# Weight loads ahead of the states' wait, and sixteen gate/up units inside the output projection stage

### What does this kernel compute?

```python
u = x * (1 + sc1) + sh1
z = u @ w_in                       # pool | q | f | i | out_gate | gate_A | gate_B
y_pool, new_buf = pool_mixer(z_pool, pool_buf, start, w_pool_grp, pool_scale)
y_hgrn, new_s = hgrn2_mixer(z_q, z_f, z_i, z_og, hgrn_s, lb, hgrn_norm_w)   # 8 heads
merged = sigmoid(z_ga) * (y_pool @ w_a) + sigmoid(z_gb) * (y_hgrn @ w_b)
x = layer_norm(ALPHA * x + g1 * (merged @ w_out), ln1_g, ln1_b)
h = x * (1 + sc2) + sh2
ffn = (silu(h @ w_gate) * (h @ w_up)) @ w_down
x = layer_norm(ALPHA * x + g2 * ffn, ln2_g, ln2_b)
```

### Which lines change?

- SyncE, heads: after a head's state load it issues units up to the first unit of the head after next (`q`, h + 2) instead of the second unit of the next head (`v`, h + 1), so three more units are issued ahead of the next wait for states.
- Gate/up: the 110 units of work get an order `FO`. The first 16 (weight units 0 to 3 on tiles 0 to 3) are issued inside the output projection stage, at the steps that `FSTEP` names: four at steps 19, 22, 27, 30, twelve from step 40 on. They use PSUM banks 2 and 3, and from step 40 on also 0 and 1; the projections therefore have two banks instead of four, and the LayerNorm's two row sums share bank 4.
- The activations `AT` lie in pieces per (weight unit, tile), so that the early ones don't overlap XR; the SiLU tiles `TF` are two instead of four. Casts and loads of gate/up units 2 to 6 move to other steps.

```diff
+        FO = [(u, ti) for ti in range(2) for u in range(2)] + [(0, 2), (1, 2)]
+        FO += [(u, ti) for u in (2, 3) for ti in range(3)] + [(u, 3) for u in range(4)] + [(u, 4) for u in range(4)]
+        FSTEP = {}
+        for f, o in enumerate((19, 22, 27, 30, 40, 40, 41, 42, 43, 44, 45, 46, 47, 48, 49, 50)):
+            FSTEP.setdefault(o, []).append(f)
+        NEARLY = 16
+        FSET = [1] * 4 + [f % 2 for f in range(4, NEARLY)]
+        FO += [(u, ti) for u in range(4, 22) for ti in range(5)]
+        FSET += [f % 4 for f in range(NEARLY, 110)]
...
 TensorE
+            def gate_up(f):
+                u, ti = FO[f]
+                c0, n = TILES[ti]
+                unit_ready(UI[("gu", u)])
+                if FPREV[f] is not None:
+                    e.wait_ge(s["at"], FPREV[f] + 1)
+                if u < 4:
+                    e.wait_ge(s["ht"], 8 * ti + 8)
+                wv = wslot(UI[("gu", u)])
+                b0 = 2 * FSET[f]
+                mm8(PS[b0][:, :n], v3(wv[:, 0:1024], 8), 0, HT, c0, n, s["ff"])
+                mm8(PS[b0 + 1][:, :n], v3(wv[:, 1024:2048], 8), 0, HT, c0, n, s["ff"])
...
-            for o in range(max(steps) + 1):
+            for o in range(51):
                 if o < 40:
...
-                    if o >= 4:
-                        e.wait_ge(s["xo"], o - 3)
-                    mm8(PS[o % 4][:, :n], v3(wslot(UI[("wo", j // 2)]), 8), (j % 2) * 128, MRG, c0, n, s["out"])
+                    if o >= 2:
+                        e.wait_ge(s["xo"], o - 1)
+                    mm8(PS[o % 2][:, :n], v3(wslot(UI[("wo", j // 2)]), 8), (j % 2) * 128, MRG, c0, n, s["out"])
                 for part in steps.get(o, []):
                     ln_part(0, part)
-            e.wait_ge(s["ht"], 40)
+                if o == 40:
+                    e.wait_ge(s["xo"], 40)
+                for f in FSTEP.get(o, []):
+                    gate_up(f)
             e.wait_ge(s["lnx"], 20)
...
+            for f in range(NEARLY, 110):
+                gate_up(f)
...
 ScalarE
+            def gate(f):
+                n = TILES[FO[f][1]][1]
+                e.wait_ge(s["ff"], 2 * f + 1)
+                if f >= 2:
+                    e.wait_ge(s["at"], f - 1)
+                e.activation(out=TF[f % 2][:, :n], in_=PS[2 * FSET[f]][:, :n], func=AF.Silu).then_inc(s["fs"], 1)
...
 VectorE
+            def gate_mul(f):
+                u, ti = FO[f]
+                n = TILES[ti][1]
+                e.wait_ge(s["fs"], f + 1)
+                e.wait_ge(s["ff"], 2 * f + 2)
+                TT(AT[u][ti], TF[f % 2][:, :n], PS[2 * FSET[f] + 1][:, :n], ALU.mult).then_inc(s["at"], 1)
+
             steps = ln_steps(0, "dve")
-            for o in range(max(steps) + 1):
+            for o in range(51):
                 if o < 40:
                     evict(0, o)
                 for part in steps.get(o, []):
                     ln_part(0, part)
+                for f in FSTEP.get(o, []):
+                    gate_mul(f)
...
 SyncE
-                load_to(UI[("v", h + 1)] if h < 7 else UI[("pool", 1)])
+                load_to(UI[("q", h + 2)] if h < 6 else (UI[("pool", 0)] if h == 6 else UI[("ma", 0)]))
+            head_out(7)
             load_to(UI[("mb", 1)])
-            head_out(7)
```

More of the change, by code:

```diff
@@ L152, in build_nc @@
         TS1 = carve_at(x2_off + 12288 + 8192, 1024, F32)
[L154 to L166, removed]
+        late_off = yhg_off + 64 * 1024
+        AT, S_off = [], late_off + 12 * 1024
+        for u in range(22):
+            row = []
+            for ti in range(4):
+                if u >= 6:
+                    off = yhg_off + (16 * ti + u - 6) * 1024
+                elif u >= 4:
+                    off = late_off + (4 + 2 * ti + u - 4) * 1024
+                elif ti == 3:
+                    off = late_off + u * 1024
+                else:
+                    off = x2_off + (4 * ti + u) * 1024
+                row.append(carve_at(off, 512, BF16))
+            row.append(carve_at(S_off + u * 256, 128, BF16))
+            AT.append(row)
+        spare_off = S_off + 22 * 256
+        assert spare_off + 3 * 1024 <= x2_off
+        tf_off = x2_off + 12288 + 8192 + 4096
+        TF = [carve_at(tf_off + i * 2048, 512, F32) for i in range(2)]
+        WD = [carve_at(x2_off + 12288 + i * 2816, 1408, BF16) for i in range(4)]
+        f_end = tf_off + 5 * 1024
+        WD += [carve_at(ut_off + i * 2816, 1408, BF16) for i in range(12)]
+        XD = [carve_at(wbf_off, 4096, F32), carve_at(wbf_off + 16384, 4096, F32)]
+        XD += [carve_at(yhg_off + i * 16384, 4096 if i < 2 else 1024, F32) for i in range(3)]
         XD = [v3(a, 8) for a in XD]
-        RBD = [TF[i // 2].bitcast(BF16)[:, (i % 2) * 512:(i % 2 + 1) * 512] for i in range(8)]
+        RBD = [carve_at(tf_off + i * 1024, 512, BF16) for i in range(5)] + [carve_at(spare_off + i * 1024, 512, BF16) for i in range(3)]
         assert max(h_end, m_end, f_end, x2_off + 12288 + 8192 + 4096) <= ARENA_F * 4, (h_end, m_end, f_end)
@@ L282, in build_nc @@
             freed[UI[("wo", u)]] = ("out", 40)
-        for u in range(22):
-            freed[UI[("gu", u)]] = ("ff", 2 * 5 * (u + 1))
+        FO = [(u, ti) for ti in range(2) for u in range(2)] + [(0, 2), (1, 2)]
[7 more added lines that the diff above has]
+        FSET += [f % 4 for f in range(NEARLY, 110)]
+        FPREV, before = [], {}
+        for f in range(110):
+            FPREV.append(before.get(FSET[f]))
+            before[FSET[f]] = f
+            freed[UI[("gu", FO[f][0])]] = ("ff", 2 * f + 2)
         names = ["cst", "sml", "ctl", "bad", "wpl", "setup", "sct", "wpgc", "co", "mod", "modt", "modx", "cast", "xi0", "xi1", "u", "us",
@@ L518, in ln_part @@
                         for tt in range(nt):
-                            i = e.matmul(PS[4 + z_][:, tt:tt + 1], lhsT=ring_[2 * (m % 4) + z_][:, tt * 128:(tt + 1) * 128], rhs=ONESB[:, 0:1], start=k == 0 and tt == 0, stop=k == 7 and tt == nt - 1)
+                            i = e.matmul(PS[4][:, 4 * z_ + tt:4 * z_ + tt + 1], lhsT=ring_[2 * (m % 4) + z_][:, tt * 128:(tt + 1) * 128], rhs=ONESB[:, 0:1], start=k == 0 and z_ == 0 and tt == 0, stop=k == 7 and z_ == 1 and tt == nt - 1)
                     i.then_inc(s["lns"], 1)
@@ L564, in _ @@
                         wv = v3(WD[2 * j + kc // 11], 11)
-                        i = e.matmul(PS[d % 4][:, :n], lhsT=wv[:, kc % 11, :], rhs=AT[ti][:, kc, :], start=kc == 0, stop=kc == 21)
+                        i = e.matmul(PS[d % 4][:, :n], lhsT=wv[:, kc % 11, :], rhs=AT[kc][ti], start=kc == 0, stop=kc == 21)
                     i.then_inc(s["dn"], 1)
@@ L731, in _ @@
                     cast_to(UI[("gu", o // 2 - 1)])
[L732 to L735, removed]
+                if o == 39:
+                    cast_to(UI[("gu", 3)])
+                if o in (41, 43):
+                    cast_to(UI[("gu", o // 2 - 16)])
+                for f in FSTEP.get(o, []):
+                    gate(f)
+            for f in range(NEARLY, 110):
+                gate(f)
+                if FO[f][1] == 2:
+                    u = FO[f][0]
                     cast_to(UI[("gu", u + 4)] if u < 18 else UI[("wd", u - 18)])
[L737 to L740, removed]
             e.wait_ge(s["at"], 110)
@@ L1014, in ln_part @@
                     seq_wait()
-                    STT(var, PS[5][:, 0:nt], 1.0 / 1024, msq, ALU.mult, ALU.subtract).then_inc(s["lnv"], 1)
+                    STT(var, PS[4][:, 4:4 + nt], 1.0 / 1024, msq, ALU.mult, ALU.subtract).then_inc(s["lnv"], 1)
                     e.wait_ge(s["lnv"], c + 1)
@@ L1070, in evict @@
                 if ti < 4:
-                    STT(X[:, j, :n], PS[o % 4][:, :n], mcol(pk + j), X[:, j, :n], ALU.mult, ALU.add).then_inc(sem, 1)
+                    STT(X[:, j, :n], PS[o % (4 if which else 2)][:, :n], mcol(pk + j), X[:, j, :n], ALU.mult, ALU.add).then_inc(sem, 1)
                 else:
@@ L1075, in evict @@
                         e.wait_ge(sem, o)
-                    seq(TT(s3(t_), s3(PS[o % 4][:, 0:128]), mrow(pk + j), ALU.mult))
+                    seq(TT(s3(t_), s3(PS[o % (4 if which else 2)][:, 0:128]), mrow(pk + j), ALU.mult))
                     seq_wait()
@@ L1088, in _ @@
                     ln_part(0, part)
[L1090 to L1097, removed]
+                for f in FSTEP.get(o, []):
+                    gate_mul(f)
+            for f in range(NEARLY, 110):
+                if FO[f] == (6, 0):
+                    e.wait_ge(s["xsp"], 16 * 5)
+                gate_mul(f)
             steps = ln_steps(1, "dve")
@@ L1224, in _ @@
             load_xr(2)
-            load_to(UI[("gu", 2)])
+            load_to(UI[("gu", 4)])
             for ti in range(5):
+                if ti >= 3:
+                    load_to(UI[("gu", ti + 2)])
                 spill(ti)
```

### Where does the old version spend its time?

How to read it: one execution, slowest core, us unless ns; L and a number is a source line. 1 busy time by engine, 2 the same in 40 slices (tenths; PEclk the granted TensorE clock), 3 DMA queues, 4 the chain that set the end, 5 groups by cost and what they waited for, 6 DMA issues and landing times.

```text
span 1583.1 us, 26329 instructions; the slowest of 8 cores (1561.0 to 1583.1 us)
## 1 busy us (share of the span) xinstructions
PE 1249.0 (79%) x8920; PEld 666.1 (42%) x8920; DVE 717.8 (45%) x1473; ACT 566.7 (36%) x894; POOL 211.2 (13%) x172
## 2 busy tenths in 40 slices
PE   1467777777767766599999886299999999889994
PEld 1243444444444442244444343244444444444443
DVE  0586775866767764522222267612221222114445
ACT  4233433434434332333333455332332222423333
POOL 0112322323223220022222012200000000000000
PEclk9988898898998978699999888599999999999995
DMA  9835052250330525322221713352221211643211
GB/s 280 276 94 157 11 157 77 86 162 30 134 131 35 192 91 16 30 74 67 66 69 67 266 54 120 112 176 72 81 75 60 72 37 37 202 159 107 67 52 69
DMA packets 80226, 163.05 MB, mean 103 GB/s; under 512 B 19808, under 2 KB 42464, under 8 KB 70368
## 3 DMA queue, kind: packets, MB, share of 16 engines
q1 hardware_dynamic: 80096, 161.36, 32.5%
HBM read 134.09 MB, written 27.26 MB: 102 GB/s over the span
## 4 chain that ended last, share of the span: by engine, by line
PE 58%; DVE 14%; issue 10%; DMA 9%; ACT 7%; DVEq 1%; POOL 1%; ACTq 0%; SPq 0%; POOLq 0%
PE PS L337 43%; PE PS L565 9%; DVE arena L753 5%; DVE arena L752 5%; DMA arena<-wada 2%; PE PS L461 2%; ACT arena L587 2%; DMA arena<-wd 2%; DMA arena<-spT 2%; DVE arena L758 2%; DMA arena<-xT 1%; DMA arena<-win 1%; ACT arena L638 1%; PE PS L528 1%; DVE arena L757 1%
## 5 line engine op out<-in xcount | busy, mean ns | idle before, releaser
L337 PE MATMUL PS<-arena 128*128 128x512 bf16 (+1 forms) x4320 | 880.8, 364 | 95.7 <-DVE arena L752 30.7
L337 PEld LDWEIGHTS PS<-arena 128*128 128x128 bf16 x4320 | 393.3, 101 | 525.7 <-issue 170.9
L752 DVE TENSOR_TENSOR arena<-arena,PS 128x512 bf16<-128x512 f32 (+3 forms) x230 | 174.6, 763 | 269.9 <-PE PS L337 247.8
L753 DVE SCALAR_TENSOR_TENSOR arena<-arena,PS 128x128 f32<-128x128 f32 (+1 forms) x336 | 137.0, 409 | 202.3 <-ACT arena L699 102.4
L753 DVE SCALAR_TENSOR_TENSOR arena<-PS,arena 128x512 f32<-128x512 f32 (+2 forms) x146 | 98.4, 685 | 185.2 <-PE PS L565 104.8
L565 PE MATMUL PS<-arena 128*128 128x512 bf16 (+1 forms) x880 | 178.3, 363 | 1.2 <-DVE arena L752 0.7
L740 ACT ACTIVATE arena<-PS 128x512 f32<-128x512 f32 (+1 forms) x110 | 58.5, 533 | 220.6 <-PE PS L337 220.6
L587 ACT ACTIVATE arena<-arena 128x2048 bf16<-128x2048 f32 (+2 forms) x68 | 117.1, 1728 | 53.0 <-DMA arena<-wd 12.5
L565 PEld LDWEIGHTS PS<-arena 128*128 128x128 bf16 x880 | 81.3, 103 | 83.0 <-issue 10.4
L752 DVE TENSOR_TENSOR arena<-arena 128x17 f32<-128x17 f32 (+9 forms) x206 | 78.9, 383 | 46.7 <-ACT arena L679 22.1
L713 ACT ACTIVATE arena<-arena 128x512 bf16<-128x512 f32 (+1 forms) x80 | 44.8, 560 | 148.6 <-DVE arena L753 126.6
(11 more groups left out here) (70 smaller groups left out, 815.7 us busy)
## 6 DMA issues: line engine op xcount, KB each, us to landing
arena<-wada SPq DMA_DIRECT2D x24, 1024.0 KB, 10.4
arena<-wgu SPq DMA_DIRECT2D x22, 1024.0 KB, 5.0
arena<-win SPq DMA_DIRECT2D x18, 1024.0 KB, 11.1
arena<-xT SPq DMA_DIRECT2D x8, 2048.0 KB, 15.5
arena<-wd SPq DMA_DIRECT2D x16, 704.0 KB, 4.5
nhs<-arena SPq DMA_DIRECT2D x8, 1024.0 KB, 5.6
arena<-wmb SPq DMA_DIRECT2D x8, 1024.0 KB, 5.1
x1s<-arena SPq DMA_DIRECT2D x4, 2048.0 KB, 7.9
```

The lines of the kernel that those rows point to most:

```text
L337: i = e.matmul(out, lhsT=wv[:, k, col:col + 128], rhs=act[:, k, c0:c0 + n], start=k == 0, stop=k == kc - 1)
L752: TT = lambda out, in0, in1, op: e.tensor_tensor(out=out, in0=in0, in1=in1, op=op)
L753: STT = lambda out, in0, sc, in1, op0, op1: e.scalar_tensor_tensor(out=out, in0=in0, scalar=sc, in1=in1, op0=op0, op1=op1)
```

### How fast was the old version?

| | |
|---|---|
| median of 3 runs | 1584.34 us (1580.51 to 1589.86) |
| the profiled execution's own time | 1584.74 us |
| its span (slowest core, core 5) | 1583.1 us; cores 1561.0 to 1583.1 |
| TensorE busy | 1249.0 us (79%) |
| VectorE busy | 717.8 us (45%) |
| ScalarE busy | 566.7 us (36%) |
| GpSimd busy | 211.2 us (13%) |
| mean granted TensorE clock of that core | 0.906 |

### What happened to the run time?

The edit saved 2.9% of the run time.

The changed kernel takes 1537.24 us (median; 1536.32 to 1540.05) against 1582.42 us for the kernel before in the same comparison: ratio 0.9709, 95% interval 0.9673 to 0.9745, which is 45 us less by the medians and 46 by the ratio. In some executions the cores of one die had a lower granted clock and took longer (one of the kernel before took 1719.81 us, that die's cores at 0.80 to 0.81); all times, medians and ratios given here leave those out. The forecast was 1536 us. The profiled execution has a span of 1535.2 us on its slowest core, which is core 5 again; the eight cores lie within 1526.3 and 1535.2 us (before 1561.0 to 1583.1).

What follows compares the result with a forecast made beforehand. TensorE was taken to wait on others' work: late casts in the heads, VectorE's normalization chain and transfers in the output projection; gate/up is TensorE alone. 1584 - 24 - 28 = 1532 us, plus 4 gives 1536 us, range 1516 to 1560.

Steps and rivals of the forecast that it cites:

- The head stage: Head stage: weight units landed before the head boundary let GpSimd's casts run early, removing TensorE waits; 24 us less.
- one sum of 36.6 us: Head stage: TensorE's waits for the rescaling, 15.2 us, plus those behind VectorE's chain, 21.4 us; most counted as removed.
- The gate/up units: Output projection and gate/up stages: sixteen full units move into the first, which has idle TensorE time; 28 us net gain.
- The first term: Gate/up stage: sixteen full units, 55.6 us, leave it, so its 325 us fall to about 269 us.
- The second: Output projection stage: grows 28 us, from units outlasting idle time, two banks instead of four, and VectorE's sixteen more tiles.
- the 4 us that were taken off for banks and bunched casts: Whole kernel: 4 us added to the forecast time for banks and casts that bunch up.
- The rival: Output projection stage grows by 56 us and another 10, heads give nothing back: about 1594 us; slower by over 0.5%: 0.03.
- Two of its mechanisms: Output projection stage: with two banks and in-order multiplications, VectorE's normalization chain stalls on each unit; 56 us and another 10.
- Its third: Head stage: early weight loads compete with the states' transfers, so the heads give nothing back.

### Why the total was right, and which terms were not

The whole change took 1537.24 us against 1582.42 us before (ratio 0.9709, 0.9673 to 0.9745). Two causes of nearly equal size make it, each shown by a run of its own: with SyncE's issue order alone the kernel took 1563.9 us against 1584.3 us (about 20 us less), with the early gate/up units alone 1562.7 us (about 22 us less).

**The head stage: right in place and nearly in size, wrong in which wait mattered.** The forecast was 24 us, from two waits of TensorE taken together: 15.2 us for the query rescaling behind a cast that waits for its weights, and 21.4 us behind VectorE's chain of 17-column operations that such a cast slows. Alone, the issue order gave about 20 us. But the step that added both waits into one sum of 36.6 us failed: they don't weigh the same. With the casts moved so that the rescaling no longer waited (15.2 us of waits down to 0.5 us), but still landing on the chain, the kernel took 1581.4 us, 3 us less. With all weights early and the casts made to start with the chain, the changed kernel took 1564.7 us, and its head stage went from 484.2 to 507.5 us, past the 503.7 us of before, though GpSimd waited 3.9 us for weights there and no longer 137.5 us.

The main cause in this stage is that a late cast of GpSimd, and the rescaling behind it, run at the same time as VectorE's serial reciprocal square root chain: an operation of 0.18 us takes up to 1.8 us, and TensorE's next group of matmuls waits for the VectorE operation behind the chain. The chains of the eight heads together took 52.9 us before and 32.3 us after, 20.6 us less, and the head stage went from 503.7 to 484.2 us, 19.5 us less. In six kernels whose head stages took 482.9 to 507.5 us, the stage without its chains took 449.7 to 452.0 us. Early loads help since they let the casts be over before the chain starts. That GpSimd no longer idles for 137.5 us, and TensorE no longer waits 15.2 us for the rescaling, is in itself worth nothing that these lengths show.

The Trainium skill, SBUF — State Buffer, section "Who interferes with whom", says that GpSimd and VectorE share one pair of SBUF ports, that an operation holds it as a whole, and that a VectorE operation with two SBUF inputs or in a two-port mode is blocked until the GpSimd operation has ended. The traces agree: the VectorE operation that began 0.14 us behind a cast ended at 214.72 us, the cast at 214.69 us; that the ports are what it waits for, no run here shows, nor whether that operation, a tensor_scalar with one input, was in a two-port mode.

**The gate/up units: the sign right, one term too small.** The forecast took 55.6 us (sixteen units) out of the gate/up stage and let the output projection stage grow by 28 us. The first term held: the rest of the gate/up stage is 267.7 us on core 5 against 269 forecast. The second was mis-sized: on core 5, from the last merge activation to the first unit that was not moved, it was 143.8 us before and is 180.4 us now, 36.6 us more. The gate/up stage gave 325.6 - 267.7 = 57.9 us, so the net on this core was about 21 us; over the eight cores it averages 21.9 us, not 28. The parts, by the averages over eight cores:

- The units behind the last projection carry the gain. Before, TensorE was busy there 1.15 of 24.40 us, waiting for the normalization of the last two tiles. With all sixteen units there and two banks, the time to the last SiLU is 451.2 us against 472.3 us with the two banks alone: 21.1 us, most of the gap. More than the gap can't be gained there: a full unit lasts 325 / 93.5 = 3.48 us in the gate/up stage of before, twelve of them 41.8 us, and what outlasts the gap is only moved.
- The four units among the projections gain little. Moved behind the last projection they made the last SiLU 5.1 us later, of the 13.9 us that they last; the other 8.1 us come back as a later last projection. In that stretch of the kernel before, the chain of work that ended last is matmuls for 36%, transfers of the first LayerNorm's input and result for 26% and VectorE for 20%. So an early unit has idle time of TensorE to fill there (33 of 119 us), but also stands ahead of projections that the rest waits for, and its multiplication stands in VectorE's order. Which of the two costs the 8.1 us, no run separates.
- Two banks instead of four cost 3 to 4 us by themselves (1579.8 against 1576.3 us). The forecast had named this cost, with no size.

**The total.** 24 + 28 - 4 = 48 us was forecast, 45 to 46 us came, and the two parts alone give 40 to 42 us. Both terms were forecast too large (24 against 20, 28 against 22), and the total is this close partly by luck: the 4 us that were taken off for banks and bunched casts cover part of the excess, and the whole change gave 3 to 6 us more than its parts alone. What those are, or whether they are scatter, stays open. About 4 us of the gain are there because the time is that of the slowest core: before, the casts hit the chains harder on some cores than on others (46.9 to 57.5 us of chains a core), and now on none (32.2 to 32.3 us).

**The rival.** The other side was 1594 us, with the stage growing by the whole 56 us and more. Two of its mechanisms were there (the early units among the projections, the banks), but they cost 8.1 and 3 to 4 us, and the growth of 36.6 us stayed well under the 55.6 us moved. Its third, early weight loads delaying the states' transfers, doesn't show: by the medians the states' load takes 8.0 us to land against 7.8 us before, and their store 5.3 us against 5.6 us.

### What carries over to other kernels?

A long wait in the profile (137.5 us of GpSimd for weights) may be worth nothing itself and still be the cause of the loss: look at what the delayed operation collides with when it finally runs, and test it by putting the collision back into the fast kernel. The collision shows as no wait at all, but as the same operation lasting longer at one place than at another (1.78 against 0.18 us), and in the busy time of its engine (717.8 against 693.2 us with 1473 instructions each). Here it was enough to keep GpSimd's casts off VectorE's short serial chain. Work that was moved into a gap in which TensorE had nothing else to do gained nearly the whole gap (21.1 of 24.4 us behind the last projection); among work that other engines wait for, more than half of it came back (8.1 of 13.9 us), though TensorE was idle for 33 us there as well.

### What did the runs show of the hardware that was not expected?

- A 17-column VectorE operation beside a GpSimd cast of 128x2048 float32 is held until the cast ends: up to 1.78 and 1.85 us in place of 0.18 us, while the cast keeps its 1.89 us. In the rows shown the VectorE operation began later and paid all of it. It was so for operations with one input (the int32 tensor_scalar, 1.78 us) and with two (the float32 scalar_tensor_tensor, 1.85 us).
- The granted TensorE clock differs between cores in the head stage with little effect on its time. In the changed kernel core 5 had a mean of 0.77 from 60 to 280 us and core 1 one of 0.87, and eight matmuls of 512 columns took 2.26 us on core 5 where they took 1.89 us before. Yet the head stages were 486.0 and 484.8 us. The rows give the stretch and its length, the busy time of PE, PEld, DVE, ACT and POOL, the granted clock, the DMA share and GB/s, core 5 first:

```profile
60.00:280.00 220.00, 170.69 (x1493) 102.49 (x1494) 152.15 (x333) 83.26 (x147) 58.37 (x36) 0.77 0.39 126
```

```profile
60.00:280.00 220.00, 160.09 (x1534) 96.54 (x1535) 153.69 (x336) 83.80 (x149) 57.58 (x36) 0.87 0.39 128
```

  TensorE is busy 170.69 us at the lower clock against 160.09 us at the higher, and most of the difference comes out of its own idle time: the head stage is 1.2 us longer. So TensorE's speed isn't what limits this stage.
